# A macaron encoder layer on eight cores: another order in the opening, output projections in plain f32, GpSimd's subtractions in quarters

## The edit

Three parts. **The opening:** the first weight slot is loaded ahead of x and the second behind it; GpSimd's small loads wait for the last tile of x; ScalarE and VectorE split slot 0, then all tiles of x, and only then square and add them up, in two square buffers, with the splits of slots 1 and 2 in between; TensorE runs `sums` behind unit 1 and `spread` behind unit 2 instead of behind the first gate and the first up unit. **The output projections:** `ya` and `wo` use raw f32 weights and inputs, so their splits and low parts are gone; the two units of `ya`, of `wo` and the first two of `gu2` take turns, two slots each; the eight slots of `ya` get eight buffers of their own in the place of `xh` and `xl`, with one semaphore for every two slots; `wo` goes on in the ring of the middle part; the first flip comes ahead of the last slot of `yb`, the second behind the first slot of `ya`. One table load of ScalarE is moved into `dn2`. **GpSimd's subtractions** are issued in quarters of 256 columns.

```diff
--- before.py
+++ after.py
@@ -47,8 +47,9 @@
 RAW_MID = (0, 1, 2, 11, 12, 13, 14, 15, 16)
-PLAIN = ("q", "gv", "gu", "go", "ga", "gb", "yb")
-RAW_TAIL, SPLIT_RING_E = (5, 6, 7, 3, 4, 0, 1, 2, 8, 9, 10), 4
+RAW_YA = (17, 18, 19, 20, 21, 22, 23, 24)
+PLAIN = ("q", "gv", "gu", "go", "ga", "gb", "yb", "ya", "wo")
+RAW_TAIL, SPLIT_RING_E = (5, 6, 9, 7, 3, 4, 8, 1, 10, 2, 0), 4
 V_N1, V_NM, V_N2, V_DT, V_AL, V_SBIAS, V_CW = 0, 8, 16, 24, 25, 26, 34
@@ -60,6 +61,7 @@
 CHUNK_WEIGHTS = (1.3, 1, 1, 0.8)
+START_SPLITS = (0, 1, 1, 2, 2, 2, 2, 2)
 class Unit:
@@ -123,8 +125,24 @@
     tail = []
-    for kind, n, s in (("ya", NB, DT // KPS), ("wo", NB, DT // KPS), ("gu2", GU2, DT // KPS), ("dn2", NB, FT // KPS)):
-        blocks(tail, kind, n, s)
+
+    def paired(out, kind):
+        both = [plan.unit(kind, 0, b) for b in range(2)]
+        per = DT // KPS // 2
+        for part in range(2):
+            for x in both:
+                for s in range(part * per, part * per + per):
+                    x.slots.append(len(plan.kts))
+                    x.kts.append(KPS)
+                    plan.kts.append((x, s))
+                    out.append((x, s))
+    paired(tail, "ya")
+    paired(tail, "wo")
+    paired(tail, "gu2")
+    for b in range(2, GU2):
+        x = plan.unit("gu2", 0, b, 0, [KPS] * (DT // KPS))
+        tail += [(x, s) for s in range(DT // KPS)]
+    blocks(tail, "dn2", NB, FT // KPS)
     return plan, ffn, kv, mid, tail
@@ -161,6 +179,7 @@
     first_mid, first_tail = mid[0][0].slots[0], tail[0][0].slots[0]
+    first_wo, first_gu2 = U["wo", 0, 0, 0].slots[0], U["gu2", 0, 0, 0].slots[0]
     ctx = ExitStack()
@@ -213,7 +232,9 @@
         raws += [tile(f"w_raw{len(raws) + j}", [P, DT * P], f32, SPLIT_AT + 4 * KB * j) for j in range(2 * SPLIT_RING)]
-        split_home = {0: (11, 14), 1: (12, 15), 2: (13, 16), 3: (17,)}
+        raws += [tile(f"w_raw{len(raws) + j}", [P, DT * P], f32, at + 4 * KB * (j % 4)) for j, at in enumerate(
+            [XH_AT] * 4 + [XL_AT] * 4)]
+        split_home = {0: (11, 14), 1: (12, 15), 2: (13, 16), 3: ("tail split",)}
         def plain(n):
@@ -222,18 +243,24 @@
                 return n % RAW_RING
-            return RAW_MID[(n - first_plain) % len(RAW_MID)] if n < first_tail else RAW_TAIL[(n - first_tail) % len(RAW_TAIL)]
+            if first_tail <= n < first_wo:
+                return RAW_YA[n - first_tail]
+            if n < first_gu2:
+                turn = n - first_plain - (len(RAW_YA) if n >= first_wo else 0)
+                return RAW_MID[turn % len(RAW_MID)]
+            return RAW_TAIL[(n - first_gu2) % len(RAW_TAIL)]
         def split_buffer(n):
-            return n % SPLIT_RING if n < first_tail else (n - first_tail + SPLIT_RING) % SPLIT_RING_E
-
+            return n % SPLIT_RING if n < first_gu2 else (n - first_gu2 + SPLIT_RING) % SPLIT_RING_E
+
+        loads = list(range(RAW_YA[0])) + [RAW_YA[0] + j // 2 for j in range(len(RAW_YA))]
         raw_of, split_of, raw_fills, raw_after, split_after = [], [], [], [], []
...
             seen[b] = seen.get(b, 0) + 1
-            raw_fills.append(seen[b])
+            raw_fills.append(2 if b in RAW_YA else seen[b])
             raw_after.append(user.get(b))
@@ -279,7 +307,7 @@
         fw = tile("fw", own, f32, H_AT)
-        oh, ol, mh, ml = (tile(n, feat, f32r, K_AT + 4 * KB * j) for j, n in enumerate(("oh", "ol", "mh", "ml")))
+        of, mf = (tile(n, feat, f32, K_AT + 4 * KB * j) for j, n in enumerate(("of", "mf")))
         x2h, x2l = (tile(n, feat, f32r, V_AT + 4 * KB * j) for j, n in enumerate(("x2h", "x2l")))
@@ -301,7 +329,8 @@
             return ctx.enter_context(nc.semaphore(name))
-        w_loaded = [sem(f"w_loaded{s}") for s in range(len(raws))]
+        w_loaded = [sem(f"w_loaded{s}") for s in range(max(loads) + 1)]
+        w_loaded = [w_loaded[j] for j in loads]
         w_hi_done, w_ready, w_ready_pool, w_used, acc_done = sem("w_hi_done"), sem("w_ready"), sem("w_ready_pool"), sem("w_used"), sem("acc_done")
@@ -432,11 +461,13 @@
-        m_flips = {(U["ya", 0, 1, 0], 2): 0, (U["wo", 0, 0, 0], 0): 1}
-        h2_flips = {(U["wo", 0, 1, 0], 2): 0, (U["gu2", 0, 0, 0], 0): 1}
-
-
-        hidden_after = {(U["gu2", 0, b + 1, 0], 3): b for b in range(GU2 - 1)}
+        o_flips = {(U["ya", 0, 0, 0], 0): 1}
+        m_flips = {(U["ya", 0, 1, 0], 2): 0, (U["wo", 0, 0, 0], 1): 1}
+        h2_flips = {(U["wo", 0, 1, 0], 2): 0, (U["gu2", 0, 0, 0], 1): 1}
+
+
+        hidden_after = {(U["gu2", 0, b + 1, 0], 3): b for b in range(1, GU2 - 1)}
+        hidden_after[U["gu2", 0, 2, 0], 1] = 0
         hidden_after[U["dn2", 0, 0, 0], 3] = GU2 - 1
@@ -445,7 +476,7 @@
         def split_lead(n):
-            return SPLIT_RING - 1 if first_mid <= n < first_tail - 1 else SPLIT_RING if n < first_tail - 1 else SPLIT_RING_E
+            return SPLIT_RING - 1 if first_mid <= n < first_wo else SPLIT_RING if n < first_mid else SPLIT_RING_E
         def slot_source(n):
@@ -473,23 +504,26 @@
             sp.dma_start(vecs[:, :], vec).then_inc(vec_in, 16)
+            sp.dma_start(raws[0][:, :], slot_source(0)).then_inc(w_loaded[0], 16)
             for k in range(DT):
                 sp.dma_start(h[:, k, :], x[0, k]).then_inc(x_in[0][k], 16)
-                if k < 2:
-                    sp.dma_start(raws[k][:, :], slot_source(k)).then_inc(w_loaded[k], 16)
-            for n in range(2, len(plan.kts)):
+            for n in range(1, len(plan.kts)):
                 b, before = raw_of[n], raw_after[n]
...
                     sp.wait_ge(*released(before))
-                if n >= first_tail and b >= RAW_RING and before is None:
+                if n == first_tail:
+                    sp.wait_ge(acc_done, U["v", 1, HEADS - 1, 0].u + 1)
+                if n >= first_gu2 and b >= RAW_RING and before is None:
                     if b < RAW_RING + 2:
...
                         sp.wait_ge(ds["qS"], 2)
-                    elif b < RAW_RING + 7:
+                    elif b == RAW_RING + 5:
                         sp.wait_ge(pr["yb"], NB)
+                    elif b == RAW_RING + 6:
+                        sp.wait_ge(pr["mix_read"], NB)
                     elif b == RAW_RING + 7:
@@ -501,15 +535,16 @@
                 nc.gpsimd.memset(consts[:, n:n + 1], v).then_inc(setup, 1)
+            for g in range(2):
+                for n in ("S", "TT", "Tf"):
+                    nc.gpsimd.memset(dn[n, g][:, :, :], 0.0).then_inc(delta_zero, 1)
+            pool.wait_ge(x_in[0][DT - 1], 16)
             pool.dma_start(ident[:, :], cst[:, 0, :]).then_inc(cst_in, 16)
...
             pool.dma_start(dn_w[:, :], rows[3, :, 0:P]).then_inc(cst_in, 16)
-            for g in range(2):
-                for n in ("S", "TT", "Tf"):
-                    nc.gpsimd.memset(dn[n, g][:, :, :], 0.0).then_inc(delta_zero, 1)
             tt = nc.gpsimd.tensor_tensor
@@ -522,7 +557,10 @@
                 pool.wait_ge(*hi_done(n))
-                tt(los[b][:, 0:w], raws[r][:, 0:w], his[b][:, 0:w].bitcast(f32), ALU.subtract).then_inc(w_ready_pool, 1)
+                for at in range(0, w, BLK // 2):
+                    part = slice(at, at + BLK // 2)
+                    last = tt(los[b][:, part], raws[r][:, part], his[b][:, part].bitcast(f32), ALU.subtract)
+                last.then_inc(w_ready_pool, 1)
                 if u is U["k", 0, 3, 0]:
@@ -751,13 +789,18 @@
             act.wait_ge(setup, 6)
+            A(st[:, 15:16], consts[:, 0:1], ACT.Copy)
             act.wait_ge(vec_in, 16)
+            splits(0)
             for k in range(DT):
...
                 A(xh[:, k, :], h[:, k, :], ACT.Copy, scale=vecs[:, V_N1 + k:V_N1 + k + 1]).then_inc(nm["hi"], 1)
-                if k == 0:
-                    splits(1)
-                square(0, k)
+            for k in range(DT):
+                if k >= 2:
+                    act.wait_ge(nm["added"], k - 1)
+                A(first_sq[k % 2][:, 0:HALF], h[:, k, :], ACT.Square).then_inc(nm["sq"], 1)
+                splits(START_SPLITS[k])
+            splits(3)
             for u in ffn[0]:
@@ -788,9 +831,13 @@
                 mid_piece(u, part)
-            for g in range(2):
+
+            def o_copy(g):
                 act.wait_ge(tl["oT"], g + 1)
-                A(oh[:, heads(g), :], bank[g, 0], ACT.Copy).then_inc(tl["oh"], 1)
+                A(of[:, heads(g), :], bank[g, 0], ACT.Copy).then_inc(tl["of"], 1)
+
+            o_copy(0)
+
             def hidden_hi(b):
@@ -799,10 +846,12 @@
                 o = slice(BLK * u.i, BLK * u.i + BLK)
+                if (u, s) in o_flips:
+                    o_copy(o_flips[u, s])
                 if (u, s) in m_flips:
...
                     act.wait_ge(tl["mT"], g + 1)
-                    A(mh[:, heads(g), :], bank[g, 1], ACT.Copy).then_inc(tl["mh"], 1)
+                    A(mf[:, heads(g), :], bank[g, 1], ACT.Copy).then_inc(tl["mf"], 1)
                 if (u, s) in h2_flips:
@@ -824,6 +873,8 @@
```

(44 more changed lines are left out.)

## What the kernel has to compute

```python
def swiglu_ffn(x, w_gate, w_up, w_down):
    return (jax.nn.silu(x @ w_gate) * (x @ w_up)) @ w_down

def hybrid_mixer(h, ...):
    n = rmsnorm(h, norm_w)
    proj = n @ w_in            # q | k | v | out-gate | beta | decay | gMLP u | gMLP v | gate A | gate B
    ...                        # causal conv + SiLU on q, k, v; l2norm of q, k
    o = gated_delta_rule_chunked(q, k, v, beta, log_alpha)
    o = rmsnorm(o, dn_norm_w) * jax.nn.silu(g_out)
    y_a = o.reshape(b, s, DN_V) @ dn_w_o
    sg = spatial_gating(gelu(gm_u), gelu(gm_v), ...)
    y_b = sg @ gm_w_o
    merged = jax.nn.sigmoid(gate_a) * y_a + jax.nn.sigmoid(gate_b) * y_b
    return merged @ w_out

def reference(x, ...):         # x: (1, 1024, 1024) float32, D_FF 2816, 8 heads of 128
    h = x
    h = h + 0.5 * swiglu_ffn(rmsnorm(h, ffn1_norm_w), ffn1_w_gate, ffn1_w_up, ffn1_w_down)
    h = h + hybrid_mixer(h, ...)
    h = h + 0.5 * swiglu_ffn(rmsnorm(h, ffn2_norm_w), ffn2_w_gate, ffn2_w_up, ffn2_w_down)
    return rmsnorm(h, final_norm_w)
```

## Where the time went without the edit

| | |
|---|---|
| time, median of 3 runs | 1470.6 us (1468.87 to 1493.76) |
| profiled execution, its own time | 1458.73 us |
| its span, slowest core | 1456.8 us (cores 1449.0 to 1456.8) |
| PE busy | 1372.9 us, 94% |
| DVE busy | 777.1 us, 53% |
| ACT busy | 598.7 us, 41% |
| POOL busy | 107.9 us, 7%; of it 34 subtractions `w_lo<-w_raw,w_hi`, mean 2339 ns |
| `w_lo` subtractions on DVE | 218, mean 1203 ns |
| chain that ended last | PE 85%, DVE 6%, ACT 5%, issue 2%, DMA 2% |
| DMA queue of the weights | 161.04 MB |

### One profiled run, no edit

The page is one execution under the profiler, slowest core; times in us unless marked ns, Lnnn a source line. Parts: engine busy times, 40 slices in busy tenths (PEclk is TensorE's granted clock), DMA queues, the critical chain, the costliest instruction groups (busy, mean ns, idle before and its releaser), DMA issues.

```text
span 1456.8 us, 25290 instructions; the slowest of 8 cores (1449.0 to 1456.8 us)
## 1 busy us (share of the span) xinstructions
PE 1372.9 (94%) x10778; PEld 1088.3 (75%) x10778; DVE 777.1 (53%) x1267; ACT 598.7 (41%) x934; POOL 107.9 (7%) x78
## 2 busy tenths in 40 slices
PE   4999999999999899999999999999969898988997
PEld 3888888888877687887887788777758565656785
DVE  4443444345677764444454345557754443417996
ACT  5222232233466623322431332536614352235885
POOL 1000000000384000000000000033400000000000
PEclk9999999999999999999999999999977989999999
DMA  4333233232523122222222222222224435438996
GB/s 141 116 101 95 93 102 99 90 101 76 159 77 102 58 88 73 73 74 74 87 73 74 75 83 61 74 81 72 61 77 178 151 118 159 131 129 282 296 335 214
DMA packets 47343, 167.74 MB, mean 115 GB/s; under 512 B 5280, under 2 KB 5424, under 8 KB 47232
## 3 DMA queue, kind: packets, MB, share of 16 engines
q1 hardware_dynamic: 45648, 161.04, 35.0%
q0 software_dynamic: 1296, 4.56, 1.0%
q10 hardware_dynamic: 288, 0.52, 0.1%
HBM read 165.58 MB, written 0.52 MB: 114 GB/s over the span
## 4 chain that ended last, share of the span: by engine, by line
PE 85%; DVE 6%; ACT 5%; issue 2%; DMA 2%; SPq 0%; DVEq 0%; ACTq 0%
PE acc L1286 21%; PE acc L1287 20%; PE acc L1288 20%; PE acc L1335 5%; PE acc L1306 2%; PE acc L1308 2%; PE acc L1307 2%; PE aux L1480 2%; DVE w_lo L854 1%; PE aux L1470 1%; ACT w_hi L562 1%; PE aux L1522 1%; DMA w_raw<-in_w_dn 1%; PE aux L1425 1%; PE aux L1363 1%
## 5 line engine op out<-in xcount | busy, mean ns | idle before, releaser
L562 ACT ACTIVATE w_hi<-w_raw 128x1024 fp32r<-128x1024 f32 (+1 forms) x252 | 261.4, 1042 | 587.6 <-PE acc L1288 556.4
L1286 PE MATMUL acc<-xh,w_hi 128*128 128x512 f32 (+1 forms) x976 | 395.9, 406 | 25.8 <-DVE w_lo L854 13.2
L1287 PE MATMUL acc<-xl,w_hi 128*128 128x512 f32 (+1 forms) x976 | 384.8, 394 | 0.0
L1288 PE MATMUL acc<-xh,w_lo 128*128 128x512 f32 (+1 forms) x976 | 384.5, 394 | 0.0
L854 DVE TENSOR_TENSOR w_lo<-w_raw,w_hi 128x1024 fp32r<-128x1024 f32 (+1 forms) x218 | 259.0, 1203 | 63.8 <-ACT w_hi L562 63.3
L1286 PEld LDWEIGHTS acc<-xh,w_hi 128*128 128x128 f32 (+1 forms) x976 | 185.3, 190 | 72.2 <-issue 19.2
L1288 PEld LDWEIGHTS acc<-xh,w_lo 128*128 128x128 f32 (+1 forms) x976 | 184.9, 189 | 40.5
L1287 PEld LDWEIGHTS acc<-xl,w_hi 128*128 128x128 f32 (+1 forms) x976 | 185.4, 190 | 39.8 <-issue 2.7
L525 POOL TENSOR_TENSOR w_lo<-w_raw,w_hi 128x1024 fp32r<-128x1024 f32 (+1 forms) x34 | 79.5, 2339 | 945.1 <-ACT w_hi L562 945.1
L1286 PE MATMUL acc<-hh,w_hi 128*128 128x512 f32 x352 | 140.2, 398 | 0.0
L1287 PE MATMUL acc<-hl,w_hi 128*128 128x512 f32 x352 | 138.0, 392 | 0.0
(11 more groups left out here) (279 smaller groups left out, 1597.9 us busy)
## 6 DMA issues: line engine op xcount, KB each, us to landing
w_raw<-in_w_gate SPq DMA_DIRECT2D x44, 512.0 KB, 3.5
w_raw<-in_w_up SPq DMA_DIRECT2D x44, 512.0 KB, 3.5
w_raw<-in_w_gu SPq DMA_DIRECT2D x44, 512.0 KB, 9.1
w_raw<-in_w_mix SPq DMA_DIRECT2D x40, 512.0 KB, 3.9
w_raw<-in_w_down SPq DMA_DIRECT2D x32, 512.0 KB, 3.5
w_raw<-in_w_dn SPq DMA_DIRECT2D x22, 512.0 KB, 13.6
w_raw<-in_w_k SPq DMA_DIRECT2D x16, 512.0 KB, 3.5
w_raw<-in_w_v SPq DMA_DIRECT2D x16, 512.0 KB, 3.5
```

Of the source, the lines that this page charges most:

```text
L562: A(his[b][:, 0:w], raws[r][:, 0:w], ACT.Copy).then_inc(w_hi_done, 1)
L1286: MM(o, hi[:, k, :], a[:, k, part], start=(k == 0), stop=False)
L1287: MM(o, hi[:, k, :], z_[:, k, part], start=False, stop=False)
L1288: last = MM(o, lo[:, k, :], a[:, k, part], start=False, stop=(k == kt - 1))
```

## On the chip

Faster: a run takes 1.3% less time than it did.

Over four runs of each the kernel after takes 1443.51 us (1439.99 to 1453.94) beside 1469.73 us (1465.97 to 1493.76): a ratio of 0.9865, 95% interval 0.9826 to 0.9905, so it is faster, by less than 2%. Ratios, and mean spans over several runs, are taken over the fast runs alone, in which neither die of the chip is much slower than the other. On a second chip the same kernel stood at 0.9920, interval 0.9893 to 0.9946. The profiled execution took 1443.8 us, with spans of 1431.5 to 1441.9 us; their mean over the eight cores fell from 1452.1 to 1436.2 us, by 15.9 us.

The account below looks back on a forecast made before the run. The prediction took TensorE, busy 94% of the span, as the bound, with gains only where it waits. Its terms, 10 + 4 + 4 + 1, gave 19 to 20 us of 1470.6, so 1451 us, range 1440 to 1461.

Parts of the forecast that it names:

- two of its steps: Last stage (second FFN), about 4 us less; earlier table load, 1 us less.
- The opening: Start of the kernel: 11 us less, minus perhaps one for cold clock; counted as 10 us in the sum.
- four units would be done at 36 us instead of two: Opening: unit 0 runs by about 17 us, the next without a gap, about four units done at 36 us.
- The output projections: `ya` and `wo`: f32 matmuls cost about 6 us over 32, but waits go; about 4 us less.
- Plain f32 is dearer for TensorE: Projections: a plain f32 matmul takes 0.87 us against about 0.69 us for three f32r matmuls.
- `gu2` and `dn2`, the two stages of the second FFN: Last stage: eight more buffers stop the DMA limiting, VectorE still holds most back; about 4 us less.
- 61 us for TensorE's floor: Last stage: 264 matmuls at 0.23 us need 61 us, against 66.
- over 10 were forecast: Last stage: loads of the second FFN start over 10 us earlier, through eight more buffers.
- The table load: ScalarE's activation table load, moved earlier: gives 1 us.
- GpSimd's quarters: GpSimd's subtractions, 34 at 2.34 us, are hidden behind matmuls; issuing them in quarters changes about nothing.

## Afterwards

### Why the prediction was right within its range, and where two of its steps missed

The forecast was 1451 us (1440 to 1461), 19 to 20 us less than before and within 2%; measured were 1443.51 us and a ratio of 0.9865 (0.9826 to 0.9905), on a second chip 0.9920 (0.9893 to 0.9946).

**The main cause** is that in the new opening TensorE, once started, no longer waits for its inputs. Before, it stood still for 7.2 us on the mean of the cores (5.8 to 8.4) between its first matmul and the first matmul of the down projection: 4.7 us for low parts of x (`xl`) and 2.5 us for the low part of a weight slot (`w_lo`). After, it stood for 0.2 us. It also starts 0.9 us earlier (9.8 instead of 10.7 us), and the down projection starts 11.1 us earlier (101.5 instead of 112.6 us). Of the 3.1 us that are left 2.6 are pace: matmuls that start more than 0.3 us behind the one before them, mostly 0.43 us instead of 0.227, and mostly behind the start or a wait. There were 27 before and 15 after. (The granted clock of these first stretches reads 1.00 in the profile all the same, as from 10 to 20 us after, core 4.)

The waits came from the order of work on ScalarE and VectorE. The longest, 2.7 to 5.1 us, came as ScalarE waited for the second weight slot (3.64 us on core 0) before it went on to the second tile of x. Then VectorE made the low part of each tile (0.75 us) and added a square (0.69 us), a step of 1.39 us against TensorE's 0.68. And VectorE took up the slot of the third unit only after a wait of 5.80 us for the statistic, which it needed for the results of the first unit (before, core 0):

```profile
33.83 0.69 DVE L900 TENSOR_TENSOR gate_s<-acc,rstd 128x512 f32<-128x512 f32 x1 [5.80 <-ACT rstd L578]
34.44 2.35 DVE L854 TENSOR_TENSOR w_lo<-w_raw,w_hi 128x1024 fp32r<-128x1024 f32 x2
```

In the new opening the splits of x come ahead of the second slot and of the squares, and those of the next slots ahead of this wait, and all three waits are gone. With the new opening as the only change the ratio was 0.9945 (0.9911 to 0.9980), and the mean span of the cores over seven runs 9.6 us shorter.

**What the late statistic does in this.** With all of the change in place but the two statistic matmuls set back behind the first gate and the first up unit, TensorE stood still for 6.09 us until the last square was added, then ran four steps at a granted clock of 0.50 (1.2 GHz), 1.28 us a step instead of 0.68. The first matmul of the down projection slid from 101.5 to 110.4 us, and the ratio to before went to 0.9984 (0.9953 to 1.0015). At 110.4 us it starts only 2.2 us earlier than in the kernel before (112.6). So the new order of the splits is worth little without the late statistic: it trades the waits for splits against one for the sum. Before, TensorE did not wait for the sum itself: its matmuls on it followed the first unit directly (25.75 us, core 0). The late statistic alone would have had no such wait to remove. Neither edit was run in the old kernel by itself, so their shares are read from the traces, and the gain belongs to both together.

**The opening: 10 us forecast, 11.1 measured.** The forecast that four units would be done at 36 us instead of two came true: the fifth unit starts at 35.71 us (core 4), the third did at 35.70 (core 0; 34.22 on core 4). Of the load order, loading the first weights ahead of all of x is worth about 1.4 us (103.7 against 102.3 us with the loads interleaved again).

**The output projections: 4 us forecast, 4.0 measured** from the first matmul of `yb` (the projection ahead of `ya` and `wo`, which was in plain f32 before) to the first of `gu2`, the second FFN (57.1 to 53.1 us), 2.8 of them ahead of `ya` and 1.2 behind its start, where the forecast had about 3.5 and 0.5. Plain f32 is dearer for TensorE, as forecast: `ya` takes 14.6 us for 16 matmuls with two groups of transposes between them, about 0.88 us each, against 0.68 for three fp32r ones at the distance of 0.227 us that the timelines show. What pays for it are the removed waits: the flips (transposes of the input), the ScalarE copy and VectorE's low part stood in a row with TensorE idle, and now the first flip is followed by a slot of `yb`. From the first `yb` matmul to the first of `gu2` TensorE waited 8.8 us before, on the mean of the cores, and 0.8 us after. The two records of a plain matmul lie 0.44 us apart, so a whole one (0.87 us) costs nearly four fp32r ones. The Trainium skill, page "FP8 and Floating Point Precision", section "TensorE Precision Notes", says that true FP32 makes four passes through the array; the trace agrees, with 0.87 / 0.227 = 3.8. With this part alone in place the ratio was 0.9989 (0.9973 to 1.0005), not clear of nothing in the time of the slowest core, while the mean span of the cores over nine runs fell by 3.4 us.

**`gu2` and `dn2`, the two stages of the second FFN: 4 us forecast, 0.7 measured** (64.9 to 64.4 and 32.2 to 32.0 us). This step failed. It took a busy VectorE (60.77 of 66 us) and a DMA share of 0.95 for the limit, and 61 us for TensorE's floor. The waits in the trace before already spoke against it: within `gu2` and `dn2` TensorE stood for only 0.75 and 1.16 us. The loads of `gu2` do start earlier. The timeline of SyncE's loads before, core 4:

```profile
1324.37 34.88 SPq L495 DMA_DIRECT2D w_raw<-in_w_gu  x18
```

and after, core 4:

```profile
1306.21 53.39 SPq L529 DMA_DIRECT2D w_raw<-in_w_gu  x26
```

That is 24.5 us ahead of `gu2` before and 31.7 us after: 7 us more lead, where over 10 were forecast. But TensorE was already the limit. With VectorE's work in these stages cut so that it was busy for 29.96 us instead of 60, and the loads cut to a DMA share of 0.67, `gu2` still took 63.0 us, and TensorE was busy for 63.31 of a 63.60 us window. The floor is 63 and not 61, as the forecast left out the transposes of the hidden tiles. One pair of them in the timeline of that run, core 4:

```profile
1363.10 0.40 PE L1355 MATMUL acc<-w_hi,x2l 128*128 128x512 f32 x1
...
1363.34 0.38 PE L1635 MATMUL aux<-ident,hid 128*128 128x128 f32 x2
...
1363.48 0.48 PE L1353 MATMUL acc<-w_hi,x2h 128*128 128x512 f32 x1
...
1363.79 0.40 PE L1354 MATMUL acc<-w_lo,x2h 128*128 128x512 f32 x1
```

The two steps around it take 0.38 and 0.31 us instead of 0.227 each, 0.24 us more; ten pairs in `gu2` make 2.4 us on top of 264 x 0.227 = 59.9. The rest of the 63.0 is about 0.4 us for a group of four transposes of the input and a wait of 0.29 us for its low part. So only 64.9 - 63.0 = 1.9 us were to be had in `gu2`. The change fetched 0.5 of them, though the wait for the low part of the input grew from 0.75 to 1.72 us. In `dn2`, 30.7 us on every core of that run, there were 1.5 us, and the change did not fetch them: in the second profile of the kernel after it took 33.2 us.

**The table load: 1 us forecast, nothing measured.** The trace of the kernel before had the answer. The end of before (core 0):

```profile
1450.45 0.63 ACT L829 ACTIVATE sq<-h 128x512 f32<-128x512 f32 x1 [5.04 <-DVE h L1250]
1451.10 1.28 ACT L833 ACT_TABLE_LOAD   x1
1451.11 1.22 DVE L1254 TENSOR_REDUCE st<-sq 128x1 f32<-128x1024 f32 x1 [0.69 <-ACT sq L829]
1452.39 0.29 ACT L833 ACTIVATE st<-st,consts 128x1 f32<-128x1 f32 x1
```

and after (core 4):

```profile
1434.94 0.63 ACT L880 ACTIVATE sq<-h 128x512 f32<-128x512 f32 x1 [5.04 <-DVE h L1294]
1435.60 1.22 DVE L1298 TENSOR_REDUCE st<-sq 128x1 f32<-128x1024 f32 x1 [0.69 <-ACT sq L880]
1436.86 0.29 ACT L884 ACTIVATE st<-st,consts 128x1 f32<-128x1 f32 x1 [1.29 <-DVE st L1298]
```

The load of the activation table ran beside VectorE's sum, which takes as long: from the square to the root 1.94 us before, 1.92 after, with the load moved. The Trainium skill, page "ScalarE: Activation LUTs", section "What ACT_TABLE_LOAD costs", gives about 1283 ns for the load and 1380 ns for a drain with it. The trace agrees on the load (1.28 us) and shows no drain here: the next activation starts 0.01 us behind it, and the measurement decides.

**GpSimd's quarters: nothing forecast, nothing measured**: with the subtractions in quarters as the only change the ratio was 1.0013 (0.9974 to 1.0052), with GpSimd busy 19 us longer.

The failed terms of the sum were 4 + 1 us, of which 0.7 came at most. The traces of one execution each hold 15.9 us where 19 to 20 were forecast. Of the 15.9, 1.0 came between the k and v units and `yb`, where no term of the sum lay, and 0.6 were given back at the end. The time of the slowest core fell by 19.8 us by the first ratio and by 12 us by the second. That the first agrees with the forecast of 19 to 20 us is luck: two of its terms, 5 us together, gave 0.7. The forecast also started from 1470.6 us, while the kernel before took 1458.73 us in its profiled execution and 1460.61 and 1461.63 us on two other chips; why it stood higher in that first comparison is not known.

### What to carry to other kernels

In an opening, first do the work that feeds TensorE, then the work that is needed only when results leave PSUM. A statistic for the results, and the matmuls on it, can wait behind units that are already fed, as long as banks are free; here its wait put ahead of them was paid a second time in the clock that followed. The two moves belong together: the splits in front make the statistic late, and the late matmuls keep TensorE from waiting for it. Before counting on a relief of VectorE or the DMA, take TensorE's own floor with every transpose in it; and read the waits of TensorE inside the stage: here they were 0.75 us in `gu2` before and 1.72 after, and relief of both others brought 1.4 us. The busy share of another engine does not by itself tell what its relief is worth. Look at what runs beside a table load before counting it.

### What the runs showed of the hardware

After TensorE had stood still for 6.09 us the granted clock was 0.50 from 25 to 30 us, and three fp32r matmuls of 512 columns took 1.28 us instead of 0.68. A plain f32 matmul of 512 columns took 0.87 us, an fp32r one 0.227 us. A pair of 128x128 transposes between fp32r matmuls cost 0.24 us. A table load of 1.28 us on ScalarE ran beside a sum of 1.22 us on VectorE, and moving it away saved nothing (1.94 and 1.92 us). Cutting GpSimd's 1024-column subtraction into four took 3.12 us in place of 2.40 us.
